# Three edits to one kernel: an interleaved matmul order in the input projection, two folds behind the block solve, one fold earlier

## The edit

There are three edits. In the half chunk, the four wide matmuls followed by four narrow ones become four pairs of one wide and one narrow; a condition that some half chunks wait for stays ahead of the last narrow matmul. The second of two shifted folds (`fold_shift(j, 3)` on VectorE, and the scaled copy `kept(j, 3)` behind it on ScalarE) moves up beside the first, from steps 5 and 9 to steps 1 and 2. The folds of tiles `nt` and `nt + 1` on VectorE move from step 8, ahead of the solve, to the end of step 12, behind the solve's last copy; the Tanh on ScalarE that reads the second of them moves from step 17 to step 14.

```diff
 # ScalarE
                     if t == 2:
                         kept(j, 2)
-                    if t == 9:
                         kept(j, 3)
...
-                    if t == 17:
+                    if t == 14:
                         act.wait_ge(tile_out, nt + 2)
                         sc.activation(zp[:, 1, :], zp[:, 0, :], ACT.Tanh, scale=0.5).then_inc(s["halved"], 1)
 # VectorE
                         fold_shift(j, 2, BANKS[4])
-                    if t == 5:
                         fold_shift(j, 3, BANKS[4] + 1)
...
                     if t == 8:
-                        fold(nt, BANKS[0], xp[:, 3:3 + T])
-                        fold(nt + 1, BANKS[0] + 1, zp[:, 0, :])
                         stt(bon, sh[:, 0, :], col(RK), k2, ALU.mult, ALU.mult).then_inc(s["rk_ok"], 1)
...
                         v.tensor_copy(sol_l, sol_t.rearrange("p s t -> p t s")).then_inc(s["sol_tr"], 1)
+                        fold(nt, BANKS[0], xp[:, 3:3 + T])
+                        fold(nt + 1, BANKS[0] + 1, zp[:, 0, :])
 # TensorE
-            def triple(bank, rows, wcol, slot, k, kt, first, last):
+            def triple(bank, rows, wcol, slot, k, kt, first, last, ready=lambda: None):
                 mm(ps[0:rows, bank, :], whi[:, slot, k, wcol], hx[:, kt].rearrange("p a t -> p (a t)"), start=first, stop=False,
                    skip_group_check=True)
+                ready()
                 return mm(ps[0:rows, bank, 0:T], wlo[:, slot, k, wcol], hhi[:, kt, :], start=False, stop=last,
                           skip_group_check=True)
 
             def half_chunk(c, slot, q, t, bank, ready=lambda: None):
-                wcol = slice(t * P, t * P + P)
                 if t == 0:
                     pe.wait_ge(lo_done, c + 1)
                 for k in range(KC):
                     kt = q * KC + k
-                    mm(ps[:, bank + t, :], whi[:, slot, k, wcol], hx[:, kt].rearrange("p a t -> p (a t)"), start=kt == 0, stop=False,
-                       skip_group_check=True)
-                for k in range(KC):
-                    kt = q * KC + k
-                    if k == KC - 1:
-                        ready()
-                    op = mm(ps[:, bank + t, 0:T], wlo[:, slot, k, wcol], hhi[:, kt, :], start=False, stop=kt == 4 * KC - 1,
-                            skip_group_check=True)
+                    op = triple(bank + t, P, slice(t * P, t * P + P), slot, k, kt, kt == 0, kt == 4 * KC - 1,
+                                ready if k == KC - 1 else lambda: None)
```

## The computation

```python
h = rmsnorm(x, norm_w[l])
p = h @ w_in[l]
pa, pb, pc, pg = jnp.split(p, [RW_COLS, RW_COLS + SSD_COLS, RW_COLS + SSD_COLS + SC_COLS], axis=-1)
oa = rwkv7_branch(pa, ...)      # token shift, decay, delta-rule state, group norm, silu gate
ob = mamba2_branch(pb, ...)     # causal conv, chunked state space, silu(z), group rmsnorm
oc = short_conv_branch(pc, ...)
yb = jnp.einsum('btnw,nwd->btnd', jnp.stack([oa, ob, oc], axis=2), w_branch[l])
merged = jnp.sum(jax.nn.sigmoid(pg.reshape(bsz, seq, 3, D_MODEL)) * yb, axis=2)
x = x + merged @ w_out[l]
return rmsnorm(x, final_norm_w)
```

## The kernel as it stood

| what | value |
| --- | --- |
| time, median of 3 runs (lowest to highest) | 1128.92 us (1128.63 to 1129.65) |
| the profiled execution: time, span | 1128.63 us, 1126.9 us |
| granted TensorE clock, mean | 0.998 |
| PE busy (matmul) | 1112.4 us, 99% |
| PEld busy (weight load) | 929.3 us, 82% |
| DVE busy | 809.6 us, 72% |
| ACT busy | 606.8 us, 54% |
| chain that ended last, by engine | PE 89%, DVE 6%, issue 2%, ACT 1%, DMA 1% |
| chain, wide matmuls L1356, narrow L1364 | 25%, 12% |

### Profiler output for the unedited kernel

The page is one execution under the profiler, slowest core; times in us unless marked ns, Lnnn a source line. Parts: engine busy times, 40 slices in busy tenths (PEclk is TensorE's granted clock), DMA queues, the critical chain, the costliest instruction groups (busy, mean ns, idle before and its releaser), DMA issues.

```text
span 1126.9 us, 22732 instructions
## 1 busy us (share of the span) xinstructions
PE 1112.4 (99%) x7918; PEld 929.3 (82%) x7918; DVE 809.6 (72%) x1241; ACT 606.8 (54%) x915; POOL 42.3 (4%) x71
## 2 busy tenths in 40 slices
PE   8999999999999999999999999999999999999997
PEld 5888888888888888888888888888888888888885
DVE  4788889798898988979888846555555555556563
ACT  6666575665756657566565645444444444435443
POOL 3000000000100000000000020000000000000000
PEclk9999999999999999999999999999999999999999
DMA  7766556565465664656555564666665575667662
GB/s 198 205 166 180 149 151 166 148 171 160 130 172 159 169 162 133 175 155 169 144 160 158 157 197 154 207 191 200 189 195 186 176 223 187 193 184 281 201 192 106
DMA packets 254412, 197.24 MB, mean 175 GB/s; under 512 B 23095, under 2 KB 206624, under 8 KB 253856
## 3 DMA queue, kind: packets, MB, share of 16 engines
q1 hardware_dynamic: 251604, 195.81, 59.8%
q10 hardware_dynamic: 2764, 0.85, 0.3%
HBM read 193.71 MB, written 2.11 MB: 174 GB/s over the span
## 4 chain that ended last, share of the span: by engine, by line
PE 89%; DVE 6%; issue 2%; ACT 1%; DMA 1%; SPq 0%; ACTq 0%; DVEq 0%
PE ps L1356 25%; PE ps L1364 12%; PE ps L1444 12%; PE ps L1445 12%; PE ps L1446 12%; PE ps L1722 3%; PE ps L1721 3%; PE ps L1723 3%; DVE wlo L837 2%; PE ps L1344 1%; PE ps L1650 1%; ACT whi L450 1%; PE ps L1477 1%; PE ps L1327 1%; PE ps L1560 0%
## 5 line engine op out<-in xcount | busy, mean ns | idle before, releaser
L837 DVE TENSOR_TENSOR wlo<-raw,whi 128x1024 fp32r<-128x1024 f32 (+1 forms) x356 | 436.4, 1237 | 223.8 <-ACT whi L450 221.9
L450 ACT ACTIVATE whi<-raw 128x1024 fp32r<-128x1024 f32 (+1 forms) x356 | 370.2, 1050 | 288.7 <-PE ps L1446 183.1
L1356 PE MATMUL ps<-hx,whi 128*128 128x512 f32 x1408 | 393.8, 401 | 0.0
L1356 PEld LDWEIGHTS ps<-hx,whi 128*128 128x128 f32 x1408 | 239.8, 188 | 41.4 <-issue 8.0
L1364 PEld LDWEIGHTS ps<-hx,wlo 128*128 128x128 f32 x1408 | 215.9, 188 | 31.9 <-DVE lots L1082 1.3
L1364 PE MATMUL ps<-hx,wlo 128*128 128x256 f32 x1408 | 225.3, 281 | 0.0
L1444 PE MATMUL ps<-whi,hx 128*128 128x512 f32 x384 | 150.9, 393 | 0.0
L1446 PE MATMUL ps<-whi,hx 128*128 128x512 f32 x384 | 149.5, 389 | 0.0
L1445 PE MATMUL ps<-wlo,hx 128*128 128x512 f32 x384 | 149.4, 389 | 0.0
L1446 PEld LDWEIGHTS ps<-whi,hx 128*128 128x128 f32 x384 | 72.1, 188 | 15.2
L1444 PEld LDWEIGHTS ps<-whi,hx 128*128 128x128 f32 x384 | 72.1, 188 | 15.0 <-issue 0.2
(11 more groups left out here) (286 smaller groups left out, 1086.0 us busy)
## 6 DMA issues: line engine op xcount, KB each, us to landing
raw<-in_w_in SPq DMA_DIRECT2D x548, 256.0 KB, 3.1
raw<-in_w_branch SPq DMA_DIRECT2D x96, 256.0 KB, 3.8
raw<-in_w_out SPq DMA_DIRECT2D x64, 256.0 KB, 3.6
o<-in_x SPq DMA_DIRECT2D x3, 1024.0 KB, 6.4
acb<-acs_rows SPq DMA_DIRECT2D x7, 256.0 KB, 3.5
out_y<-lots SPq DMA_DIRECT2D x5, 256.0 KB, 2.8
o<-in_x SPq DMA_DIRECT2D x2, 512.0 KB, 5.1
lots<-in_final_norm_w SPq DMA_DIRECT2D x1, 1024.0 KB, 10.6
```

The costliest lines, as they stand in the source:

```text
L450: sc.activation(whi[:, slot, :, 0:width], raw[:, slot, :, 0:width], ACT.Copy).then_inc(hi_done, 1)
L837: tt(wlo[:, slot, :, 0:width], raw[:, slot, :, 0:width], whi[:, slot, :, 0:width].bitcast(F32), ALU.subtract).then_inc(lo_done, 1)
L1356: mm(ps[:, bank + t, :], whi[:, slot, k, wcol], hx[:, kt].rearrange("p a t -> p (a t)"), start=kt == 0, stop=False, skip_group_check=True)
```

## Expected

The prediction took TensorE to set the time; pairs and early fold cost nothing, and the Tanh's delay of 0.33 us in eight iterations added 2.6 us, giving 1131.4 us, between 1126.5 and 1135.5.

## Timing with the edit

Slower: a run takes 0.63% more time than it did.

The changed kernel takes 1136.21 us (median, 1135.41 to 1137.24), the kernel before 1129.14 us in the same comparison: a ratio of 1.0063, with a 95% interval of 1.0046 to 1.0081. It is slower by about 7.1 us. The profiled execution took 1135.55 us, with a span of 1133.8 us and a granted clock of 0.997.

A forecast was written before the change was run, and what follows sets the result against it.

The forecast's parts named there:

- What bounds the kernel: TensorE, busy in 99% of the span and at full clock, sets the time; other engines matter only where it waits.
- The pairs: TensorE's half chunk: more switches between wide and narrow matmuls add no gap, leaving a half chunk at 1.40 us.
- The mechanism at the Tanh: Behind the solve: ScalarE must run the Tanh, 0.41 us, before issuing the DMAs; split and `tx` move by as much.
- The term: Tanh behind the moved folds: solve starts earlier by two folds, about 0.33 us shows per iteration, 2.6 us over eight.
- The early fold: The earlier second shifted fold falls in a stretch where TensorE does not wait; no cost was given.
- case of 8 us: If the solve's input lands late, it does not start earlier: up to 1.0 us lost per iteration, 8 us in all.

## Afterwards

### Why the prediction was right in direction and too small in size

The main cause, of some 4.3 of the 7.1 us, is one wait in ScalarE's program. The Tanh that was moved to step 14 waits for the second of two folds, which the same edit put behind the solve on VectorE; ScalarE's two DMAs of the solve's result come next in its program and are issued 0.71 us behind the solve's last copy instead of 0.03 us; the split of the next chunk follows them, and VectorE's low part and then its product `tx`, which TensorE needs behind step 18, stand behind that split. The changed kernel with only this Tanh put back at step 17 loses 2.8 us instead of 7.1; the folds moved alone cost 4.9 us with the Tanh at step 14 and 0.7 us, inside the noise, with the Tanh at step 17. Most of the rest is the second shifted fold, moved from step 5 to step 1: 2.4 us when only this is changed.

- **What bounds the kernel.** The prediction said that TensorE sets the time and others count only where it waits. That held: every loss that an experiment isolated ends in a wait of TensorE, and the work of the engines hardly changed (VectorE 810.8 us against 809.6).
- **The pairs.** It said that four switches between wide and narrow matmuls cost what one costs, nothing. The pairs alone gave a ratio of 1.0003 (0.9994 to 1.0013), and a pair takes 0.35 us in either order. In sum this held, but not step by step: half chunks in pairs are 0.016 us shorter ahead of the main loop and about 0.01 us longer in parts of it, 0.2 us per iteration, and in that kernel a shorter wait at step 18 paid this back. In the changed kernel no wait pays it back: an iteration's other steps are 0.18 us longer, less 0.54 us gained once ahead of the loop, by this estimate some 0.9 us in all.
- **The mechanism at the Tanh.** It said that the Tanh behind the folds holds ScalarE's DMAs, that split and `tx` move with them, and that this path has no slack. The runs show the path: with one fold behind the solve the DMAs leave 0.37 us behind the copy and the kernel loses 2.0 us, a quarter of a microsecond in each of eight iterations. The reason that was given is not the one found: the prediction let the DMAs wait for the Tanh to run, 0.41 us, and the trace has them issued at the Tanh's start (338.12 and 338.11 us). What they wait for is the fold that the Tanh reads.
- **The size of it, the step that failed first.** The term was put at 0.33 us per iteration, on the premise that the solve starts earlier by the two folds, so that the second fold ends where the copy ended before, and a part of the Tanh's length is left over. It measured 0.6 us (4.9 us over eight iterations). The solve does not start earlier: its input DMA landed at 325.20 us in the kernel before, where the solve starts at 325.26, and at 327.92 in the changed kernel, where it starts at 327.94 behind 0.67 us of idle VectorE. The two folds had been filling the time of that DMA; taken out, they left a hole, and put behind the copy, the second ended 0.66 us behind it (338.07 against 337.41) and not where the copy had ended. It is so in every iteration: with both folds behind it and the Tanh at step 17, the solve starts 15.2 to 15.6 us behind the iteration's first matmul in the seven full iterations, and 15.5 to 15.6 us before the change. Had the solve started earlier as predicted, next to nothing of the 0.33 us would be left, by an estimate from these traces: the DMAs leave 0.05 us behind the second fold, and 0.03 us behind the copy before, and the Tanh's length does not count; that the term had the right sign is luck in part. The prediction named this case, "its input lands late, up to 1.0 us per iteration, 8 us in all", but did not choose it, though the kernel before shows the last of these DMAs issued at 322.80 and a solve that starts 2.46 us later.
- **The early fold, the step that was wrong.** The second shifted fold, moved up, was said to fall where TensorE does not wait, and no cost was put down for it. Made alone it costs 2.4 us (1.0022, 1.0013 to 1.0032): VectorE's scores of the RWKV block come later, and the last narrow matmul of step 5 waits for them: 0.23 us on average over the seven full iterations, 1.6 us in all; most of the rest is at step 18 of the first and the last iteration. TensorE showed no idle time at step 5 before, but the scores ended only 0.54 us ahead of that matmul, and a delay of 0.39 us showed.
- **A wait that was not foreseen, and cost nothing by itself.** TensorE also waits ahead of step 16 for the first fold, which frees the PSUM bank that the step writes: 0.6 us per iteration. With the Tanh at step 17 this wait stays and steps 18 and 19 shrink by 0.51 us. In the changed kernel it is where most of the lost time is seen, and not what causes it: the loss is the later end of the path through ScalarE to `tx`.
- **The range.** Its upper end, 1135.5 us, left no room for the prediction's own case of 8 us, which gives 1136.9 us, nor for two terms that were both too small: 4.9 us for the folds and 2.4 us for the early fold, which sum to 7.3 us where 7.1 us were measured. That the case of 8 us lies near the 7.1 us is luck: it had the folds alone at 8 us and the early fold at nothing.

The order of ScalarE's program is what makes the wait costly. The Trainium skill, "TensorE: Matmul & The Clock Gate", section "Architectural detail: the array is 16× 32×32, not 1× 128×128", says that the queues of ScalarE and VectorE are strictly first in, first out; this trace agrees, as the DMAs are issued at 338.12 us with the Tanh at 338.11, though the data they carry had been ready since 337.41.

### What to carry to other kernels

Where an engine issues a DMA that others wait for, look at what stands ahead of the issue in its program: an item of 0.4 us costs its wait, not its length, and an item with no hurry belongs behind the issue. Work on an engine just ahead of a DMA's landing is free while it ends first, so moving it away gains nothing, and moved behind it delays by its length whatever waits for it. On VectorE itself the two folds cost nothing behind the copy, as they fell into a wait for ScalarE that shrank from 1.39 to 0.72 us; find the landing, and what waits for the moved work, before you count the gain. A wait that appears in the list of waits is not yet the cause of a loss: take away what could cause the loss, see whether the time comes back though the wait stays, and compare the steps behind it.

### What the runs showed of the hardware

The solve's input comes in four DMAs of 8 KB each, and small did not make them quick: the chain of waits of the changed kernel has it with 2.39 us from the start of the last issue to the landing. The profile page of the same kernel has a median of 3.1 us for the DMAs of 256 KB that bring the weights.

```profile
324.83 0.65 SPq L293
325.48 0.05 issue
325.53 2.39 DMA lots<-ad
327.92 0.02 issue
327.94 0.16 DVE lots L1010
```

The first line is SyncE's issue of the third of four such DMAs, 0.65 us; the fourth is issued next, and the solve starts 0.02 us behind its landing. The Trainium skill, "DMA: Bandwidth & Descriptors", section "Rules for kernel authors", advises to issue a DMA early, compute, and wait late, so that the fixed cost is overlapped; the kernel before does that with the two folds, and the 0.67 us of idle time in the changed kernel are what it had hidden.
